# Three loops for three sizes of expert, router weights held still, and norms sent by chunk

## The chip, the core and the metric

The kernel runs on one core of one Trainium2 chip, as one launch. The metric is the time on the device in microseconds (us). Before the change it is 1818.53 us, the median of three runs (1818.48 to 1818.73). Names used below: PE is TensorE (matmuls) and PEld its loads of stationary tiles, DVE is VectorE, ACT is ScalarE, POOL is GpSimd, SP is SyncE, which issues most DMAs.

## The reference

One decoder step of two layers for 256 prompt tokens and 8 x 4 sample tokens, which share all weights (D = 1024, fp32). Layer 0 mixes by attention and a recurrent rule and then has a dense SwiGLU (width 2816). Layer 1 has a pooling mixer and then a mixture of 8 experts, of which each token takes the best two. Every sub-layer reads `rms_norm(x, g) * (1 + scale) + shift` and adds `gate * f(...)` to x; shift, scale and gate come from a condition vector, one for the prompt and one for each sample sequence. The part that matters here:

```
logits = einsum('btd,de->bte', h, router_w) + router_b
top_v, top_i = top_k(logits, 2);  gates = softmax(top_v)
y = sum over e of combine[..., e] * swiglu(h, wg[e], wu[e], wd[e])     # width 3584
```

288 tokens take 576 places. Worked out from the reference's own inputs, experts 0 to 7 get 42, 28, 174, 137, 65, 37, 43 and 50 of them. Each expert has 44 MB of weights.

## The kernel before

The program is written out by hand, one block per engine, and engines meet at semaphores. Activations lie with features on partitions: `xT`, `hT` are [128, 8 chunks, 288 tokens]. All matmuls go through the helper `mm` (L1128), so the trace names them by tiles. An fp32 matmul of the program appears in the trace as two LDWEIGHTS and two MATMULs.

Norms. For each of the four norms ACT squares, PE sums, and ACT takes the root (`root`, L1859 and L1860), which gives `rstd`. DVE then runs `mean_of` (L2220: all of hT = xT * rstd at once) and `modulated` (L2228, L2229: gain and shift of the samples; L2232: gain and shift of the prompt, chunk by chunk, each chunk raising `h_ready`, on which PE waits).

Router. PE multiplies with the tokens stationary and the 8 router columns moving (L1795 on), then turns all of hT into rows of tokens (L1806), then ranks the chosen places. DVE adds the bias to the logits (L2663), picks the top two, numbers the places (`moe_number`) and computes a plan (`moe_plan`): which expert runs in which turn, of which kind, with which columns. The plan is written as one word per turn, from which each engine takes bits in `slot_of_plan`.

Experts. An expert is heavy above 64 tokens and light otherwise. Heavy ones keep weights stationary and stream tokens, 144 columns (MID) or 176 (CAP); light ones keep 64 tokens stationary and stream weights. Expert 0 runs first; then the heavy ones in order of falling load, each paired with a light one, round by round; then the remaining light ones. An expert has 4 rounds. A round uses six tiles of a ring (gate, up and down, in two parts, 11 MB in all), and SP loads each tile again as soon as PE has used it, so the ring holds one round ahead at most. On PE all rounds are one loop (`moe_tensor`, L930): inside it, if the turn holds a heavy expert, `heavy_round` in one of two copies (`by_kind`, L923), and if it holds a light one, `light_round`; after the loop `heavy_rows` turns the result. ACT and DVE have loops of the same shape. ACT's queue also holds the copies for the adaLN projections (`ada`) and for the token rows.

Of the kernel before, what the change touches and what calls it, by code (L numbers as in the profile page):

```python
# [10 lines left out]
ALU = mybir.AluOpType  # L11
# [20 lines left out]
CAP, MID, HALF = 176, 144, 64  # L32
# [156 lines left out]
class Named:  # L189
# [5 lines left out]
    def __call__(self, name):  # L195
        if name not in self.made:
# [8 lines left out]
               "mix_ready exts_zero ext_done picked top_ready placed planned numbered weighted y2 y0 y1"),  # L205
    "scalar": ("siluc c_copied lf_exp lf_ln wl_tanh gl_sigmoid kk_squared kk_rooted qk_squared qk_rooted "
               "so_copied fst_copied gn_squared gn_rooted gate_spread top_exped scaled2 scaled0 scaled1"),
    "tensor": ("c_turned vec_turned vec2_turned lf_turned last_turned um_mm so_mm fst_mm route_mm rank_mm"),
    "gpsimd": ("vrow_zero silucT_zero last_zero lf_spread hats s0t_scaled tables_zero pad_zero"),
# [75 lines left out]
def build_program(nc, a, y_p, y_s, k_p, k_s, v_p, v_s, lf_p, lf_s, st_p, st_s, sh_p, sh_s, pool_p, pool_s):  # L285

    ctx = ExitStack()
    with ctx:
# [34 lines left out]
        routerw = sb("routerw", [P, DC, NE])  # L323
# [139 lines left out]
        small = sb("small", [P, 64])  # L463

# [75 lines left out]
        at_seq = R.cut(ITEMS, ITEMS)  # L540
        assert R.at <= 3 * HW, R.at
# [183 lines left out]
        def heavy_rows(pe, k, heavy, done):  # L725
# [3 lines left out]
            for at, b in ((0, 0), (P, 2)):  # L729
                w = min(P, k - at)  # L730
                for c in range(DC):
# [3 lines left out]
                    if c % 4 == 3:  # L735
                        m.then_inc(s("moe_rows"), 1)

        def slot_of_plan(engine, i):

            word = engine.value_load(plan[0:1, bass.ds(i, 1)], min_val=0, max_val=4095)  # L740
            parts = []
            for at, top in ((0, 1), (1, 1), (2, 1), (3, 1), (4, 15), (8, 15)):
                parts.append(engine.snap((word >> at) & top, min_val=0, max_val=top))
            return parts

        def take_tokens(act, i):

            held, _, _, both, x, _ = slot_of_plan(act, i)
# [30 lines left out]
        def scalar_items(act):  # L779

            B = banks.tiles
            with act.Fori(0, ITEMS) as i:
                held, many, light, both, x, heavy = slot_of_plan(act, i)
# [7 lines left out]
                def rows_copied(k):  # L791
                    act.wait_ge(*after("rows_out", 32 * x))
                    act.wait_ge(s("moe_rows"), 4 * heavy + 1)
                    act.activation(yrow[:, 0, 0:512], B[0][:, :], ACT.Copy)
# [3 lines left out]
                def rows_stored(k):  # L798
                    act.dma_start(slab[bass.ds(row, P), :], yrow[:, 0, :]).then_inc(s("rows_out"), 16)
                    act.dma_start(slab[bass.ds(row + P, k - P), :], yrow[0:k - P, 1, :]).then_inc(s("rows_out"), 16)  # L800

                with act.If(held + light > 0):
                    with act.Fori(0, ROUNDS) as r:
                        first = act.snap(ROUNDS * x + r, min_val=0, max_val=ROUNDS * ITEMS)
                        R = act.snap(first + r * both, min_val=0, max_val=ROUNDS * ITEMS)
                        with act.If(held > 0):
                            by_kind(act, many, lambda k: scalar_heavy(act, R, k))
                            with act.If(r == ROUNDS - 1):
                                by_kind(act, many, sums_out)
# [5 lines left out]
                    with act.If(held > 0):  # L815
                        by_kind(act, many, rows_copied)
# [8 lines left out]
                    with act.If(held > 0):  # L825
# [4 lines left out]
                        by_kind(act, many, rows_stored)  # L830
# [31 lines left out]
        def vector_items(dve):  # L862

            B = banks.tiles
            with dve.Fori(0, ITEMS) as i:
                held, many, light, both, x, heavy = slot_of_plan(dve, i)
# [10 lines left out]
                def rows_copied(k):  # L877
                    dve.wait_ge(*after("rows_out", 32 * x))
                    dve.wait_ge(s("moe_rows"), 4 * heavy + 2)
                    dve.tensor_copy(yrow[:, 0, 512:D], B[1][:, :])  # L880
# [2031 lines left out]
```

## Time and profile before

| | |
|---|---|
| median of three runs | 1818.53 us |
| the profiled execution's own time | 1820.28 us |
| its span, first to last instruction | 1818.4 us |
| PE busy / PEld busy | 1672.1 / 1229.0 us |
| DVE / ACT / POOL busy | 357.4 / 229.9 / 91.4 us |
| DMA, mean over the span | 264 GB/s |
| mean granted clock of TensorE | 0.956 of full speed |

The page's fourth part follows the last instruction back: 79% of the span is matmuls of L1128. The stages are the start and layer 0's mixer (to about 390 us), the dense SwiGLU (396 to 672), the pooling mixer (674 to 712), norm 3, router and plan (712 to 776), and the experts (776 to 1791); the rest is the combination of expert rows. Rows of a timeline are: start in us, busy us, engine, line, operation, output <- input, shapes, count, and in brackets the idle time before it and who ended it.

### The profile page before, as it was taken

The page shows a single profiled execution, that of the slowest core. Times are in us where ns is not written, and L with a number is a line of the kernel's source. Part 1 is how long each engine was busy: PE and PEld are TensorE (multiplying, and loading weights), DVE is VectorE, ACT ScalarE, POOL GpSimd, SP SyncE. Part 2 cuts the span into 40 slices and gives each one's busy share as a digit, 9 for nine tenths or more (in the row PEclk, how much of TensorE's full clock was granted, in tenths as well). Part 3 has the DMA queues.
Part 4 walks back from the last instruction along what each step waited for, and adds up shares of the span by engine and source line. Part 5 has one row for each costly group of instructions (what it writes and reads, how often), then busy time and mean ns, then how long its engine had stood idle before and what let it go on. Part 6 is the DMA issues. An engine that isn't in the chain of part 4 may idle for free.

```text
span 1818.4 us, 28152 instructions
## 1 busy us (share of the span) xinstructions
PE 1672.1 (92%) x11184; PEld 1229.0 (68%) x11185; DVE 357.4 (20%) x752; ACT 229.9 (13%) x458; POOL 91.4 (5%) x142
## 2 busy tenths in 40 slices
PE   5999899889999998887999999999999999999873
PEld 3677676667777765632769788688779778876321
DVE  2225753520111137600000000100000000001002
ACT  2114333210000012200100000100000100000001
POOL 5000420100000004000000000000000000000001
PEclk8999899799999998898999999999999999999987
DMA  9762234742653467079968879899999989999994
GB/s 337 260 239 93 86 94 98 244 153 93 231 185 139 162 231 255 2 274 387 393 241 328 325 266 336 317 316 386 349 340 368 345 317 342 384 349 339 394 387 178
DMA packets 234962, 480.19 MB, mean 264 GB/s; under 512 B 16319, under 2 KB 90435, under 8 KB 234755
## 3 DMA queue, kind: packets, MB, share of 16 engines
q1 hardware_dynamic: 229259, 470.47, 72.0%
q0 software_dynamic: 4080, 5.44, 1.0%
q10 hardware_dynamic: 1552, 3.28, 0.5%
q8 instruction: 52, 0.85, 0.2%
q14 instruction: 19, 0.16, 0.0%
HBM read 472.13 MB, written 7.38 MB: 264 GB/s over the span
## 4 chain that ended last, share of the span: by engine, by line
PE 80%; DMA 6%; DVE 5%; SPq 4%; issue 2%; ACT 1%; ACTq 0%; DVEq 0%
PE bank L1128 79%; DMA ring<-in_moe_w_up 5%; SPq L2821 1%; SPq L2828 1%; SPq L2803 1%; SPq L2813 1%; DMA ring<-in_w_in 1%; DVE wide L2220 0%; DVE wide L2645 0%; DMA ring<-in_state_rwkv 0%; PE bank L734 0%; PE bank L1322 0%; DVE wide L2236 0%; DVE ring L2503 0%; ACT other L767 0%
## 5 line engine op out<-in xcount | busy, mean ns | idle before, releaser
L1128 PE MATMUL bank<-wide,ring 128*128 128x144 f32 (+4 forms) x4560 | 688.1, 318 | 16.8 <-issue 7.1
L1128 PEld LDWEIGHTS bank<-wide,ring 128*128 128x128 f32 (+2 forms) x4560 | 609.4, 184 | 100.5 <-issue 31.5
L1128 PE MATMUL bank<-ring 128*64 128x512 f32 (+4 forms) x1824 | 296.3, 480 | 40.1 <-DMA ring<-in_moe_w_up 26.8
L1128 PE MATMUL bank<-other,ring 128*128 128x144 f32 (+3 forms) x1760 | 269.4, 321 | 0.0
L1128 PEld LDWEIGHTS bank<-other,ring 128*128 128x128 f32 (+1 forms) x1760 | 245.6, 187 | 23.2 <-issue 4.2
L1128 PEld LDWEIGHTS bank<-ring 128*64 128x64 f32 (+2 forms) x1824 | 120.5, 150 | 196.5 <-issue 187.7
L1128 PE MATMUL bank<-ring,other 128*64 128x512 f32 x560 | 128.0, 596 | 8.4 <-ACT other L767 8.4
L840 DVE TENSOR_TENSOR other<-other,bank 64x512 f32<-64x512 f32 (+1 forms) x40 | 24.5, 612 | 441.9 <-ACT other L764 441.9
L1128 PEld LDWEIGHTS bank<-ring,other 128*64 128x64 f32 x560 | 38.4, 137 | 75.4 <-issue 64.3
L858 DVE TENSOR_TENSOR other<-other,bank 128x288 f32<-128x288 f32 (+3 forms) x48 | 20.9, 436 | 339.2 <-PE bank L1128 313.1
L1128 PEld LDWEIGHTS bank<-const,other 64*128 64x128 f32 (+3 forms) x624 | 54.9, 166 | 36.6 <-issue 30.3
L764 ACT ACTIVATE other<-bank 64x512 f32<-64x512 f32 (+1 forms) x40 | 21.6, 540 | 394.5 <-PE bank L1128 382.6
L1128 PE MATMUL bank<-const,other 64*128 64x64 f32 (+4 forms) x624 | 62.4, 264 | 0.9 <-DVE other L840 0.6
L777 ACT ACTIVATE other<-bank 128x288 f32<-128x288 f32 (+3 forms) x48 | 18.9, 396 | 350.1 <-PE bank L1128 331.5
L1838 ACT ACTIVATE other<-bank 128x512 f32<-128x512 f32 (+6 forms) x71 | 35.5, 527 | 154.1 <-PE bank L1128 128.3
L1128 PE MATMUL bank<-ring,silucT 128*32 128x512 f32 x384 | 48.9, 637 | 5.7 <-DMA ring<-in_ada_w 5.7
L2782 POOL TENSOR_TENSOR small<-const 128x1 f32<-128x1 f32 x1 | 0.2, 192 | 1061.5 <-DMA expert_rows<-ring 1061.5
L2598 DVE TENSOR_TENSOR other<-other,bank 128x288 f32<-128x288 f32 x22 | 10.0, 454 | 163.5 <-PE bank L1128 163.5
L2119 ACT ACTIVATE other<-bank 128x288 f32<-128x288 f32 x22 | 9.0, 410 | 214.6 <-PE bank L1128 214.6
L767 ACT ACTIVATE other<-bank 128x256 f32<-128x256 f32 (+1 forms) x40 | 14.3, 357 | 157.1 <-PE bank L1128 157.1
L1128 PE MATMUL bank<-other 128*128 128x288 f32 (+3 forms) x128 | 31.9, 426 | 2.2 <-DVE wide L1095 1.1
L1128 PE MATMUL bank<-wide,const 128*128 128x288 f32 (+1 forms) x82 | 26.3, 461 | 6.4 <-DVE wide L2236 2.4
(364 smaller groups left out, 848.2 us busy)
## 6 DMA issues: line engine op xcount, KB each, us to landing
ring<-in_moe_w_gate SPq DMA_DIRECT2D x32, 2048.0 KB, 8.4
ring<-in_moe_w_up SPq DMA_DIRECT2D x32, 2048.0 KB, 12.8
ring<-in_moe_w_down SPq DMA_DIRECT2D x32, 2048.0 KB, 16.7
ring<-in_ada_w SPq DMA_DIRECT2D x24, 2048.0 KB, 10.5
ring<-in_moe_w_gate SPq DMA_DIRECT2D x32, 1536.0 KB, 11.1
ring<-in_moe_w_up SPq DMA_DIRECT2D x32, 1536.0 KB, 14.8
ring<-in_moe_w_down SPq DMA_DIRECT2D x32, 1536.0 KB, 16.5
ring<-in_w_in SPq DMA_DIRECT2D x5, 2048.0 KB, 9.1
```

The source lines that it names most:

```text
L764: act.activation(sg[0:HALF, part, 0:P * n], B[part][HALF:P, 0:P * n], ACT.Silu).then_inc(s("moe_silu"), 2)
L767: act.activation(eaT_few[:, j0:j0 + n, :], B[TURN + part][:, 0:n * HALF].rearrange("p (j q) -> p j q", j=n), ACT.Copy).then_inc(s("moe_sil ...
L777: act.activation(sg[:, p % 2, 0:w], B[2 * (p % 2)][:, 0:w], ACT.Silu).then_inc(s("moe_silu"), 3 if p == 3 else 1)
L840: dve.tensor_tensor(ea[0:HALF, part, 0:P * n], sg[0:HALF, part, 0:P * n], B[part][0:HALF, 0:P * n], ALU.mult)\
L858: dve.tensor_tensor(eaT[:, 2 * p:2 * p + n, 0:k], sg[:, p % 2, 0:n * k].rearrange("p (c q) -> p c q", c=n), B[2 * (p % 2) + 1][:, 0:n * k] ...
L1128: return pe.matmul(out, lhsT, rhs, start=start, stop=stop, skip_group_check=True)
L1838: me.give(act.activation(out, in_, ACT.Copy), sem)
L2598: do(TT(ffact[:, i % 2, n % 4, :], ffsilu[:, n % 2, :], banks[f"up{n}"][:, 0:N], ALU.mult), s("act_ready"))
L2803: sp.dma_start(dst, src).then_inc(s(f"slot{place_of(g)}"), 16)
L2813: sp.dma_start(dst, src).then_inc(s("small_loaded"), 16)
L2821: return sp.value_load(pages[0:1, NPG * q + j:NPG * q + j + 1], min_val=0, max_val=a["cache_fox_k"].shape[1] - 1)
L2828: sp.dma_start(dst, src).then_inc(s(sem), 16)
```

## The change

- A third heavy kind, LOW: a heavy expert with at most 96 tokens runs with 96 columns. The plan gets one more bit (4 more DVE operations), `by_kind` a third branch on PE, ACT and DVE. With 96 columns `heavy_rows` turns one block of rows and the stores are two halves of 96 rows.
- PE's loop over the rounds moves inside the kinds: a light expert alone has its own loop, which comes first, and each heavy kind has a loop with a heavy and a light round in it. The three waits at the head of a round are done once per turn.
- The router's weights, padded to 32 columns (a POOL memset at the start, on which SP waits), become the stationary operand; four chunks go to four column groups of the bank, DVE copies the partial sums, and a second small matmul (`fold`) adds them up. The turning of hT into rows is split around this.
- Norms 1 to 3: DVE scales the samples first, by gain before the root is there; the prompt is done by chunk in one operation (x * gain * rstd, `h_scaled`), and ACT adds the shift (`shifted`) and raises `h_ready`. ACT does all eight chunks before what stood behind the root in its queue.

On PE at the router ("routerw", "wide" hold weights and hT; "const" the identity and the fold; "low" the picked places), before:

```order
L1128 MATMUL bank<-const,modT 128x128 x8
L1128 MATMUL bank<-routerw,wide 128x8 x16
L1128 MATMUL bank<-routerw,wide 32x8 x8
L1806 MATMUL bank<-const,wide 128x128 x16
L1806 MATMUL bank<-const,wide 32x128 x8
L1128 MATMUL bank<-low,const 128x8 x3
```

and after, at the same place:

```order
L1156 MATMUL bank<-const,modT 128x128 x8
L1156 MATMUL bank<-wide,routerw 32x288 x8
L1833 MATMUL bank<-const,wide 128x128 x4
L1156 MATMUL bank<-const,wide 128x8 x2
L1156 MATMUL bank<-const,wide 32x8
L1833 MATMUL bank<-const,wide 128x128 x12
L1156 MATMUL bank<-low,const 128x8 x3
```

The 24 router matmuls became 8 and 3, and of the 24 token transposes 4 stand ahead of the fold, 12 behind it and 8 behind the rank matmuls ("low").

On PE in the experts' loop, at the end of a heavy round of the 176 kind ("other,ring" is the down projection), before:

```order
L1128 MATMUL bank<-other,ring 128x176 x32
L707 REGISTER_ALU
L1128 MATMUL bank<-other,ring 128x176 x24
L925 UNCONDITIONAL_BRANCH
L693 REGISTER_ALU x2
L693 ISA
L693 REGISTER_ALU
L693 ISA
L696 ISA
L1128 MATMUL bank<-wide,ring 128x144 x32
```

and after:

```order
L1156 MATMUL bank<-other,ring 128x176 x32
L709 REGISTER_ALU
L1156 MATMUL bank<-other,ring 128x176 x24
L963 COMPARE_AND_BRANCH
L674 ISA
L675 ISA
L1156 MATMUL bank<-ring 64x512 x16
```

What follows the 176 code in the program was the 144 code, over which the branch goes; now it is the light round of the same loop ("ring", 512 columns).

On ACT behind the root of norm 2 ("rstd"; L2128 copies pooled rows, L1838 is the copy helper), before:

```order
L1860 ACTIVATE rstd<-rstd 128x288 [waits act_chain]
L2128 ACTIVATE other<-bank 128x32x15 [waits vector_once,pb_mm] x2
L1838 ACTIVATE other<-bank 128x512 [waits folded,ada_mm] x4
L1838 ACTIVATE other<-bank 48x512 [waits hl_mm] x2
L1838 ACTIVATE other<-bank 128x512 [waits folded,ada_mm] x2
```

and after:

```order
L1898 ACTIVATE rstd<-rstd 128x288 [waits act_chain]
L1910 ACTIVATE wide<-wide,modT 128x256 [waits h_scaled] x8
L2176 ACTIVATE other<-bank 128x32x15 [waits vector_once,pb_mm] x2
L1876 ACTIVATE other<-bank 128x512 [waits folded,ada_mm] x4
L1876 ACTIVATE other<-bank 48x512 [waits hl_mm] x2
```

Eight shifts, each waiting for DVE's chunk, came in ahead of the pooled rows and the adaLN copies.

The diff, cut to its core:

```diff
-CAP, MID, HALF = 176, 144, 64
+CAP, MID, LOW, HALF = 176, 144, 96, 64
...
-        def by_kind(engine, many, body):
+        def by_kind(engine, many, low_, body):
 
             with engine.If(many > 0):
                 body(CAP)
             with engine.Else():
-                body(MID)
+                with engine.If(low_ > 0):
+                    body(LOW)
+                with engine.Else():
+                    body(MID)
...
             with pe.Fori(0, ITEMS) as i:
-                held, many, light, both, x, heavy = slot_of_plan(pe, i)
-
-                with pe.If(held + light > 0):
+                held, many, light, both, x, heavy, low = slot_of_plan(pe, i)
+
+                def heavy_item(k):
                     with pe.Fori(0, ROUNDS) as r:
                         first = pe.snap(ROUNDS * x + r, min_val=0, max_val=ROUNDS * ITEMS)
-                        pe.wait_ge(s("xe_ready"), 2 * i + 2)
-                        pe.wait_ge(*after("out_act", 3 * heavy))
-                        pe.wait_ge(*after("out_dve", 3 * heavy))
                         turn = pe.snap(first + r * both, min_val=0, max_val=ROUNDS * ITEMS)
-                        with pe.If(held > 0):
-                            by_kind(pe, many, lambda k: heavy_round(pe, mm, turn, k, heavy))
+                        heavy_round(pe, mm, turn, k, heavy)
                         with pe.If(light > 0):
                             light_round(pe, mm, turn + both)
-                    with pe.If(held > 0):
-                        by_kind(pe, many, lambda k: heavy_rows(pe, k, heavy, ROUNDS * x + ROUNDS + ROUNDS * both))
+                    heavy_rows(pe, k, heavy, ROUNDS * x + ROUNDS + ROUNDS * both)
+
+                with pe.If(held + light > 0):
+                    pe.wait_ge(s("xe_ready"), 2 * i + 2)
+                    pe.wait_ge(*after("out_act", 3 * heavy))
+                    pe.wait_ge(*after("out_dve", 3 * heavy))
+                    with pe.If(held < 1):
+                        with pe.Fori(0, ROUNDS) as r:
+                            turn = pe.snap(ROUNDS * x + r, min_val=0, max_val=ROUNDS * ITEMS)
+                            light_round(pe, mm, turn)
+                    with pe.Else():
+                        by_kind(pe, many, low, heavy_item)
...
+            do(TS(alive, load, float(LOW), None, ALU.is_le))
+            do(TT(at_low, at_seq, spread(alive, 1, ITEMS), ALU.mult))
+            do(dve.tensor_reduce(slot_low, at_low, AX.X, ALU.add))
...
+            do(STT(slot_kind, slot_low, 4096.0, slot_kind, ALU.mult, ALU.add))
...
-            b = banks.open(pe, "route", (s("logits"), 3))
-            for blk, (t0, w) in enumerate(BLK):
-                for c in range(DC):
-                    if blk == 0:
-                        pe.wait_ge(s("h_ready"), 3 * DC + c + 1)
-                    last = mm(b[0:w, NE * blk:NE * (blk + 1)], hT[:, c, t0:t0 + w], routerw[:, c, :], c == 0, c == DC - 1)
+            b = banks.open(pe, "route", once("part_copied"))
+            for c in range(DC):
+                pe.wait_ge(s("h_ready"), 3 * DC + c + 1)
+                last = mm(b[32 * (c % 4):32 * (c % 4) + 32, 0:N], routerw[:, c, :], hT[:, c, :], c < 4, c >= 4)
             last.then_inc(once.give("route_mm"), 1)
...
+            rows_of_h(0)
+            pe.wait_ge(*once("part_copied"))
+            b = banks.open(pe, "logit", (s("logits"), 3))
+            for blk, (t0, w) in enumerate(BLK):
+                last = mm(b[0:w, NE * blk:NE * (blk + 1)], router_part[:, t0:t0 + w], K("fold")[:, 0:NE], True, True)
+            last.then_inc(once.give("logit_mm"), 1)
+            for n in range(1, 4):
+                rows_of_h(n)
...
             last.then_inc(once.give("rank_mm"), 1)
+            rows_of_h(4)
+            rows_of_h(5)
...
+            def shifted(i):
+
+                shift = modT[i // 2][:, 24 * (i % 2):24 * (i % 2) + 8, :]
+                for c in range(DC):
+                    act.wait_ge(s("h_scaled"), DC * (i - 1) + c + 1)
+                    v = hT[:, c, 0:NP]
+                    me.give(act.activation(v, v, ACT.Identity, bias=shift[:, c, 0:1]), s("h_ready"))
...
+                if i:
+                    hs = by_seq(hT[:, :, NP:N])
+                    do(TT(hs, by_seq(xT[:, :, NP:N]), spread(gainT[i][:, :, 1:9], 3, NT), ALU.mult))
                 dve.wait_ge(s("rooted"), i + 1)
-                do(TT(hT[:, :, :], xT[:, :, :], spread(rstd[:, :], 1, DC), ALU.mult))
+                if i == 0:
+                    do(TT(hT[:, :, :], xT[:, :, :], spread(rstd[:, :], 1, DC), ALU.mult))
...
+                    if i:
+                        me.give(STT(v, xT[:, c, 0:NP], gainT[i][:, c, 0:1], rstd[:, 0:NP], ALU.mult, ALU.mult), s("h_scaled"))
+                        continue
...
             dve.wait_ge(*once("route_mm"))
+            do(dve.tensor_copy(router_part, banks["route"][:, 0:N]), once.give("part_copied"))
+            dve.wait_ge(*once("logit_mm"))
```

## Rows read from the trace of the kernel before

**Rows 1.** The page's first part: engine busy us (share of the span) xinstructions

```profile
PE 1672.1 (92%) x11184; PEld 1229.0 (68%) x11185; DVE 357.4 (20%) x752; ACT 229.9 (13%) x458; POOL 91.4 (5%) x142
```

**Rows 2.** PE's groups by form: shapes xcount | busy us, mean ns | idle before

```profile
L1128 PE MATMUL bank<-wide,ring 128*128 128x144 f32 x1792 | 223.3, 288 | 4.3 <-issue 4.3
L1128 PE MATMUL bank<-ring 128*64 128x512 f32 x640 | 156.1, 644 | 39.0 <-DMA ring<-in_moe_w_up 25.6 <-issue 13.4
L1128 PE MATMUL bank<-wide,ring 128*128 128x176 f32 x896 | 134.7, 313 | 2.9 <-issue 2.9
```

**Rows 3.** Stretches: us, busy PE PEld DVE ACT POOL, clock, DMA share, GB/s

```profile
1028.71:1099.84 71.13, 70.71 (x444) 58.15 (x442) 3.82 (x7) 3.50 (x8) 0.00 (x0) 1.00 0.85 310
1494.03:1556.20 62.17, 61.75 (x444) 49.26 (x442) 3.58 (x7) 3.32 (x8) 0.00 (x0) 1.00 0.97 353
1427.00:1686.00 259.00, 251.91 (x1796) 201.08 (x1795) 19.39 (x38) 16.95 (x40) 0.00 (x0) 0.99 0.96 348
1710.62:1738.86 28.24, 22.16 (x106) 9.33 (x107) 1.91 (x3) 1.79 (x4) 0.00 (x0) 0.93 1.04 390
```

**Rows 4.** PE's timeline in a round of the last pair

```profile
1494.03 27.71 PE L1128 MATMUL bank<-wide,ring 128*128 128x144 f32 x224
...
1535.39 10.96 PE L1128 MATMUL bank<-ring 128*64 128x512 f32 x56
```

**Rows 5.** PEld's timeline: runs of loads whose matmuls are short

```profile
682.82 1.86 PEld L1128 LDWEIGHTS bank<-const,other 128*128 128x128 f32 x16 [0.84 <-issue]
...
788.50 0.96 PEld L1128 LDWEIGHTS bank<-const,other 64*128 64x128 f32 x8 [0.60 <-issue]
...
794.40 0.74 PEld L1128 LDWEIGHTS bank<-const,other 64*128 64x128 f32 x6 [0.81 <-issue]
```

**Rows 6.** PE's timeline at the experts' start and behind branches

```profile
775.91 12.66 PE L1128 MATMUL bank<-ring 128*64 128x512 f32 x56 [7.72 <-issue]
...
933.79 13.93 PE L1128 MATMUL bank<-ring 128*64 128x512 f32 x56 [3.48 <-issue]
...
1430.19 29.37 PE L1128 MATMUL bank<-wide,ring 128*128 128x144 f32 x224 [2.14 <-issue]
```

**Rows 7.** DMA queues from 925 to 936 us: packets, MB, share

```profile
q8 instruction: 1, 0.02, 0.6%
```

**Rows 8.** DVE's timeline around norm 1

```profile
373.55 0.48 DVE L2236 SCALAR_TENSOR_TENSOR wide<-bank,modT,wide 128x256 f32<-128x256 f32 x1 [2.94 <-PE bank L1128]
...
391.86 2.56 DVE L2220 TENSOR_TENSOR wide<-wide,rstd 128x2304 f32<-128x2304 f32 x1 [2.33 <-ACT rstd L1860]
394.46 0.42 DVE L2228 TENSOR_TENSOR wide<-wide,gainT 128x256 f32<-128x256 f32 x1
...
395.38 2.67 DVE L2232 TENSOR_SCALAR wide<-wide,gainT,modT 128x256 f32<-128x256 f32 x8
```

**Rows 9.** PE's timeline behind norm 1

```profile
395.94 6.37 PE L1128 MATMUL bank<-wide,ring 128*128 128x288 f32 x16 [6.97 <-DVE wide L2232]
```

**Rows 10.** The page's groups: an ACT pass over 256 columns, mean ns behind busy

```profile
L767 ACT ACTIVATE other<-bank 128x256 f32<-128x256 f32 (+1 forms) x40 | 14.3, 357 | 157.1 <-PE bank L1128 157.1
```

**Rows 11.** Timeline of PE, then DVE, at the pooling mixer

```profile
682.84 1.93 PE L1128 MATMUL bank<-const,other 128*128 128x9 f32 x16
...
696.42 2.19 PE L1128 MATMUL bank<-wide,other 128*128 128x288 f32 x8
...
703.84 0.48 DVE L2236 SCALAR_TENSOR_TENSOR wide<-bank,modT,wide 128x256 f32<-128x256 f32 x1
```

**Rows 12.** DVE's timeline from norm 3 to the plan

```profile
715.75 2.56 DVE L2220 TENSOR_TENSOR wide<-wide,rstd 128x2304 f32<-128x2304 f32 x1 [1.42 <-ACT rstd L1860]
...
727.85 0.30 DVE L2663 TENSOR_TENSOR low<-bank,routerb 128x8 f32<-128x8 f32 x3 [5.91 <-PE bank L1128]
...
734.31 0.17 DVE L989 COPY low<-bank 128x8 f32<-128x8 f32 x1 [3.71 <-PE bank L1128]
...
747.06 0.28 DVE L1045 TENSOR_TENSOR low<-low 128x121 f32<-128x121 f32 x1
```

More of the change, by code:

```diff
@@ L322, in build_program @@
         fbias = sb("fbias", [H, 1])
-        routerw = sb("routerw", [P, DC, NE])
+        routerw = sb("routerw", [P, DC, 32])
         routerb = sb("routerb", [P, NE])
@@ L746, in take_tokens @@
         def take_tokens(act, i):
-            held, _, _, both, x, _ = slot_of_plan(act, i)
+            held, _, _, both, x, _, _ = slot_of_plan(act, i)
             at = act.value_load(plan[0:1, bass.ds(x + COL * NPLAN, 1)], min_val=0, max_val=2 * N)
@@ L782, in scalar_items @@
             with act.Fori(0, ITEMS) as i:
-                held, many, light, both, x, heavy = slot_of_plan(act, i)
+                held, many, light, both, x, heavy, low = slot_of_plan(act, i)
                 def sums_out(k):
@@ L798, in rows_stored @@
                 def rows_stored(k):
+                    if k <= P:
+                        for p in range(2):
+                            act.dma_start(slab[bass.ds(row, k), 512 * p:512 * (p + 1)], yrow[0:k, 0, 512 * p:512 * (p + 1)])\
+                                .then_inc(s("rows_out"), 16)
+                        return
                     act.dma_start(slab[bass.ds(row, P), :], yrow[:, 0, :]).then_inc(s("rows_out"), 16)
@@ L865, in vector_items @@
             with dve.Fori(0, ITEMS) as i:
-                held, many, light, both, x, heavy = slot_of_plan(dve, i)
+                held, many, light, both, x, heavy, low = slot_of_plan(dve, i)
                 def sums_out(k):
@@ L1037, in moe_plan @@
             do(STT(kind_of[:, NE:ITEMS], load[:, NE:ITEMS], 0.0, kind_of[:, NE:ITEMS], ALU.is_gt, ALU.mult))
-            slot_kind, slot_light, seq, hseq, heavies = (slot_of[:, row, :] for row in range(5))
+            slot_kind, slot_light, seq, hseq, heavies, slot_low = (slot_of[:, row, :] for row in range(6))
             places = K("iota")[:, 0:ITEMS]
@@ L1109, in moe_sync @@
             with sp.Fori(1, ITEMS) as i:
-                held, _, light, both, x, _ = slot_of_plan(sp, i)
+                held, _, light, both, x, _, _ = slot_of_plan(sp, i)
                 with sp.If(held + light > 0):
@@ L2688, in _ @@
             me.step(pool.memset(silucT[:, :, :], 0.0), once.give("silucT_zero"))
+            me.step(pool.memset(routerw[:, :, :], 0.0), once.give("routerw_zero"))
             for dst, src in vector_rows()[1]:
```

57 lines of the change are left out of this document (37 added, 20 removed).

## The prediction

> **What bounds the kernel now.** I read the page's busy line first: PE works for 92% of the span [rows 1], so time is to be had only where PE's own work shrinks or its waits go. Then the groups of matmuls by form [rows 2], which tell which kinds of expert really ran. One fp32 matmul of the program shows as two MATMULs. A heavy expert needs (112 hidden + 56 down) x 4 rounds x 2 = 1344 of them, 896 in the hidden part: 1792 rows at 144 columns are two experts, 896 at 176 are one. A light expert has 128 with 512 columns in hidden part 0: 640 rows are five. That agrees with the counts of the reference's inputs (42, 28, 174, 137, 65, 37, 43, 50): 174 ran at 176, 137 and 65 at 144. Only the expert with 65 changes kind; it has the lowest load of the heavy ones, so it runs in the last of three pairs of a heavy and a light expert, from 1427 to 1686 us.
>
> Third, the stretches [rows 3]. A light round by itself lasts 28.24 us with DMA at a share of 1.04 and 390 GB/s: it is bound by its 11.01 MB. A round of a pair moves twice that, which at 390 GB/s takes 56.5 us, but it lasts 71.1 us (176) and 62.2 us (144) with PE busy nearly throughout. The pairs are bound by PE, the lone light experts by DMA; this ranks every term below.
>
> **The 96-column kind.** In a round of the last pair the 336 MATMULs of the heavy expert take 1535.39 - 1494.03 = 41.36 us, 123.1 ns each [rows 4]. What are 96 columns worth? No row has them with a full 128x128 fp32 stationary tile. From below: time per MATMUL over the whole groups is 223.3/1792 = 124.6 ns at 144 and 134.7/896 = 150.3 at 176 [rows 2], 0.80 ns a column, so 85 ns at 96 if columns alone count. From above: 123, no gain. Between them stand the weight loads. Sixteen loads of 128 columns whose matmuls have only 9 columns take 1.86 us; with 64 columns eight take 0.96 and six 0.74 us [rows 5]. Two more cost 0.22 us, eight more 0.90: 110 to 112 ns each. A load of 128 columns thus repeats every 111 ns however short its matmul is, and each MATMUL here has a load of its own. I take 111: 336 x 12 ns = 4.0 us a round, 16.0 us over four. The round becomes 58.2 us, still above the 56.5 us of its weights, so PE keeps all of it. If columns alone counted, DMA would become the bound; its slack from 1427 to 1686 us is 259 x (1 - 348/390) = 27.9 us, the most that this edit can give.
>
> The Trainium skill is divided here. "TensorE: Matmul & The Clock Gate", section "Back-to-back issue gap", prices an isolated matmul by its columns plus a constant, which leads to the second case below; its section "LDWEIGHTS (loading the stationary operand)" prices a load by its columns over 1.2, an estimate of 106.7 ns for 128, which would make the term 22 us. The trace has 111 ns for the load, and that value stands.
>
> **Loops by kind.** PE's program held heavy 176, heavy 144 and then one light round in one loop; a light round of the 176 pair was reached by a jump over the 144 code. The first such jump shows as 3.48 us idle ("issue") and a light hidden part of 13.93 us, against 10.96 us in a later round [rows 4, 6]; one instruction block arrives in that stretch [rows 7]. The light code now follows its heavy code, so up to 3.5 + 3.0 = 6.5 us go in a pair bound by PE; I take 5. The first light expert started after 7.72 us of "issue" [rows 6], with a jump over both heavy kinds; the light loop now stands first. I take 2.5 us of the 3.5 that one such jump costs.
>
> Against this, the code between experts spreads out. From the order, the matmuls of the loop grow from 2 x 168 + 53 + 32 to 3 x 168 + 4 x 53 + 40. The end of the loop and the start of the next kind are far jumps, made when nothing is queued on PE but eight or sixteen transposes. Switching experts now costs 2.14 us of idle, and once 1.6 us of slow first matmuls (29.37 against 27.71) [rows 4, 6]. Three switches stand ahead of a PE-bound pair: light to 176, to 144, to 96. I charge one block of 3.5 us at each, 10.5 us; bounds 0 and, with three blocks and a slow restart of 3 us each, 40. The switch to the last light expert is hidden behind its DMA.
>
> Hoisting PE's three waits out of the round costs nothing: they were met before round 0. Rows of the 96 kind need 8 transposes and two smaller stores, under 1 us.
>
> **Norms by chunk.** Before, DVE scales all of hT (2.56 us), treats the samples twice (0.42 each) and then sends chunks at 0.33 us; PE starts 395.94 - 391.86 = 4.1 us after rstd [rows 8, 9]. After, the first sample step is done while ACT takes the root; behind it stand 2 x 0.46, then STTs of 256 columns at about 0.48 (as the residual's STT [rows 8]) and an ACT pass of 0.36 [rows 10] with about 0.3 for handovers: first chunk after 2.1 us. Norm 1 gains 2.0 us (bounds 0 and 2.2), since the dense FF behind it is all PE. ACT's table load for Silu moves behind its eight shifts, still under PE's first gate tile.
>
> At norm 2 the last chunk is ready after 0.92 + 3.84 + 0.5 = 5.3 us instead of the 6.2 that norm 1 shows (395.38 + 2.67 - 391.86 [rows 8]), 0.9 us early for DVE's pooling chain. But ACT's queue holds the copies that PE's adaLN folds wait for, and they now stand behind the eight shifts: the fold at 682.84 us moves some 5.4 us, PE idles and restarts slowly, and the pool matmuls of 696.42 [rows 11] come near 703, when DVE's residuals, at 703.84 before, could have started 0.9 us earlier [rows 11]. I book a loss of 1.0 us (from -0.9 to +3).
>
> At norm 3 the router is the target. Before: DVE starts at 715.75 and gets its logits at 727.85, 12.1 us later, the last 5.91 of them idle behind PE [rows 12]. After: last chunk at 5.3 us, the last two of 16 MATMULs 1.1, DVE's copy 0.5, fold matmuls about 1.6: 8.5 us, so 3.6 us early. The rank matmuls no longer stand behind all 24 token transposes and gain another 1 to 1.8 us for DVE's 734.31 [rows 12]. The plan then grows by four small operations, about 1.0 us with gaps (one of that kind takes 0.28 [rows 12]), on the path to the second gather. Net 4.0 us, bounds 1 and 5.4. The new memset of routerw lies under SP's first loads and costs nothing.
>
> **Sum.** -16.0 - 5.0 - 2.5 + 10.5 - 2.0 + 1.0 - 4.0 = -18.0 us. The profiled execution took 1820.28 us (span 1818.4 [rows 1], 1.9 outside); 1820.28 - 18.0 = 1802.3, and as the runs' median, 1818.53, lies 1.75 below that execution, I forecast 1800.5 us.
>
> **Rivals.**
> Columns alone set the pace at 96 (about 85 ns). For it: 144 and 176 do follow their columns [rows 2]. Against: three streams of short matmuls at 111 ns [rows 5]. The pair then runs at DMA's pace and the term is 28 instead of 16: 1788.5 us.
>
> Far jumps cost more than they save, ending slower. At each of the three switches PE misses the loop's end, its head and the next kind: 3 x 3.5 + 3 = 13.5 us, 40 in all instead of 10.5, and 1830 us. For it: the one clear miss in the trace costs 6.5 us [rows 4, 6], and the matmuls in the loop grew by four fifths. Against: a switch already holds a jump back and one forward, and costs 2.14 us [rows 6]. It turns the sign from 9.5 us a switch. The Trainium skill's "Runtime: NRT & Kernel Launch", section "Instruction fetch mechanics", says that a taken branch outside what is held forces a fetch, and that PE holds 2048 instructions; four instructions to a matmul make some 1,600 before and 2,900 now, an estimate by which this rival grows likelier than rows alone make it.
>
> The last pair's gain is eaten by the ring: DMA there already works 0.97 of the time [rows 3], and if frees come too late to lift it above 353 GB/s, the 16 us shrink to about 3: 1813 us. Against: 390 GB/s whenever PE waits.
>
> The new kind never runs, were the load at 64 or over 96: the term goes, 1816.5 us. Two heavy groups at 144 [rows 2] and the counts speak against it.
>
> **How the numbers follow.** Forecast 0.66, columns alone 0.14, jumps 0.07, ring 0.09, kind unused 0.04. A change under 0.2%, 3.6 us, can't be told from none. The forecast's own spread is about 10 us either way (jumps 0 to 20, the rest within bounds). The range 1784 to 1815 takes in columns alone with cheap jumps, and the ring, and leaves out the heavy jumps. Faster: the first two cases and most of the ring, 0.87; same 0.07 (ring, unused kind); slower 0.06.
>
> **What would show it.** The last pair's heavy hidden part at 96 columns near 25 us for 224 MATMULs (111 ns; 19 if columns alone), its round near 58 us with DMA near 380 GB/s. The first light round of the 176 pair without idle before it. "Issue" idle at the switches: 5 to 6 us each as forecast, over 9 for the rival. Logits some 8.5 us after DVE's first step of norm 3; norm 1's first matmul near 2.1 us after rstd; pool matmuls later against the end of the FF. Wrong would be a light round in the pairs that grows, blocks fetched in every round, or two groups still at 144.

## The result, and the profile after

The changed kernel takes 1852.94 us (median of 4 runs, 1852.54 to 1853.99) against 1818.63 for the kernel before: ratio 1.0188, 95% interval 1.0171 to 1.0206. It is 34 us slower where 18 us faster were forecast, and outside the range. The profiled execution has a span of 1850.9 us.

The page's first part, after (engine busy us, share of the span, instructions), beside [rows 1]:

```profile
PE 1657.0 (90%) x11150; PEld 1212.4 (66%) x11151; DVE 352.8 (19%) x756; ACT 237.9 (13%) x481; POOL 89.7 (5%) x143
```

PE works 15 us less than before, and the span is 32.5 us longer: the loss is idle time of PE. PE's groups by form (busy, mean ns | idle before), beside [rows 2], tell what kind of idle:

```profile
L1156 PE MATMUL bank<-ring 128*64 128x512 f32 x640 | 156.2, 645 | 44.6 <-issue 23.3 <-DMA ring<-in_moe_w_up 21.3
L1156 PE MATMUL bank<-wide,ring 128*128 128x176 f32 x896 | 136.9, 316 | 7.5 <-issue 7.5
L1156 PE MATMUL bank<-wide,ring 128*128 128x144 f32 x896 | 113.1, 290 | 24.2 <-issue 24.2
L1156 PE MATMUL bank<-wide,ring 128*128 128x96 f32 x896 | 102.8, 278 | 20.0 <-issue 20.0
```

The new kind ran (896 at 96). Each heavy kind begins with one long "issue", time in which PE waited for nothing that the profile shows; it stands at a switch, the step from one expert or pair to the next. Summed over all forms, "issue" idle was 21.6 us before and is 76.0 now. PE's timeline at the start of the experts, at the first light round of the 176 pair, and at the four switches, beside [rows 6]:

```profile
765.06 13.55 PE L1156 MATMUL bank<-ring 128*64 128x512 f32 x56 [3.61 <-issue]
875.16 35.81 PE L1156 MATMUL bank<-wide,ring 128*128 128x176 f32 x224 [7.55 <-issue]
...
927.61 10.96 PE L1156 MATMUL bank<-ring 128*64 128x512 f32 x56
...
1188.93 29.96 PE L1156 MATMUL bank<-wide,ring 128*128 128x144 f32 x224 [24.17 <-issue]
...
1462.78 27.08 PE L1156 MATMUL bank<-wide,ring 128*128 128x96 f32 x224 [19.97 <-issue]
...
1720.33 13.78 PE L1156 MATMUL bank<-ring 128*64 128x512 f32 x56 [19.67 <-issue]
```

Before, the third of them is the last line of [rows 6], and the other three are:

```profile
879.93 33.67 PE L1128 MATMUL bank<-wide,ring 128*128 128x176 f32 x224 [2.87 <-issue]
...
1176.23 27.70 PE L1128 MATMUL bank<-wide,ring 128*128 128x144 f32 x224 [2.14 <-issue]
...
1685.86 10.96 PE L1128 MATMUL bank<-ring 128*64 128x512 f32 x56 [2.19 <-issue]
```

So 62.0 us are new. What moves in them is code. It comes in packets of 16 KB, blocks of 256 instructions: the trace has 40 packets up to the experts for the 10,218 instructions that PE runs there. The queue that carries PE's instructions (packets, MB, share; the view of [rows 7]) from 1164 to 1192 us, the switch to 144, in the kernel before:

```profile
q8 instruction: 1, 0.02, 0.2%
```

And in the changed kernel, seven packets for one; the first starts at 1166.7 us, 1.9 us into the idle, the last at 1188.8, as the matmuls begin again:

```profile
q8 instruction: 7, 0.11, 2.1%
```

The stretches add up to the span's 32.5 us:

| from, to | before | after | difference |
|---|---|---|---|
| start of the experts | 775.91 | 765.06 | -10.9 |
| first light expert, to 176 | 104.0 | 110.1 | +6.1 (idle +4.7) |
| pair at 176, to the next | 296.3 | 313.8 | +17.5 (idle +22.0, jump to the light round -6.5, slow first matmuls +2.1) |
| pair at 144, to the next | 254.0 | 273.9 | +19.9 (idle +17.8, slow first matmuls +2.3) |
| last pair, to the light expert | 255.7 | 257.6 | +1.9 (idle +17.5, rounds -14.7, 8 transposes fewer -0.9) |
| last light expert, to the end | 132.5 | 130.6 | -2.0 |

### The profile page after: what moved, and what is told of

It reads as the page before. It is cut to its first block, busy times and chain, and to the rows that moved or that the text cites. A ratio compares the mean times of both kernels' runs of the same rounds, so it can differ in the third digit from the quotient of the medians.

```text
span 1850.9 us, 27999 instructions
## 1 busy us (share of the span) xinstructions
PE 1657.0 (90%) x11150; PEld 1212.4 (66%) x11151; DVE 352.8 (19%) x756; ACT 237.9 (13%) x481; POOL 89.7 (5%) x143
## 4 chain that ended last, share of the span: by engine, by line
PE 81%; DMA 6%; issue 5%; SPq 3%; DVE 3%; ACT 2%; ACTq 0%; DVEq 0%
PE bank L1156 80%; DMA ring<-in_moe_w_up 4%; DMA ring<-in_ada_w 1%; SPq L2884 1%; SPq L2891 1%; SPq L2865 1%; DMA ring<-in_state_rwkv 0%; ACT other L771 0%; ACT L1898 0%; PE bank L738 0%; DVE ring L2562 0%; PE bank L1350 0%; SPq L2915 0%; ACT wide L1910 0%; DVE wide L2740 0%
## 5 line engine op out<-in xcount | busy, mean ns | idle before, releaser
L1156 PE MATMUL bank<-wide,ring 128*128 128x288 f32 (+5 forms) x4560 | 682.9, 317 | 59.0 <-issue 51.7
L1156 PE MATMUL bank<-other,ring 128*128 128x176 f32 (+4 forms) x1760 | 264.6, 318 | 0.0
L1156 PEld LDWEIGHTS bank<-other,ring 128*128 128x128 f32 (+1 forms) x1760 | 240.8, 188 | 23.3 <-issue 4.2
L870 DVE TENSOR_TENSOR other<-other,bank 128x352 f32<-128x352 f32 (+5 forms) x48 | 19.5, 407 | 379.7 <-PE bank L1156 379.7
L768 ACT ACTIVATE other<-bank 64x512 f32<-64x512 f32 (+1 forms) x40 | 21.6, 541 | 393.6 <-PE bank L1156 393.6
L781 ACT ACTIVATE other<-bank 128x352 f32<-128x352 f32 (+5 forms) x48 | 17.9, 373 | 390.9 <-PE bank L1156 390.9
## 6 DMA issues: line engine op xcount, KB each, us to landing
ring<-in_ada_w SPq DMA_DIRECT2D x24, 2048.0 KB, 10.5
```

The lines of the kernel that those rows point to most:

```text
L768: act.activation(sg[0:HALF, part, 0:P * n], B[part][HALF:P, 0:P * n], ACT.Silu).then_inc(s("moe_silu"), 2)
L781: act.activation(sg[:, p % 2, 0:w], B[2 * (p % 2)][:, 0:w], ACT.Silu).then_inc(s("moe_silu"), 3 if p == 3 else 1)
L870: dve.tensor_tensor(eaT[:, 2 * p:2 * p + n, 0:k], sg[:, p % 2, 0:n * k].rearrange("p (c q) -> p c q", c=n), B[2 * (p % 2) + 1][:, 0:n * k] ...
L1156: return pe.matmul(out, lhsT, rhs, start=start, stop=stop, skip_group_check=True)
```

## Experiments

Theory J: the idle is code that PE fetches for its jumps. The loop over the experts grew from some 1,710 instructions (counted in the compiled program) to 3,090, and a switch jumps to the loop's end, back to its head and out to a kind. Rivals: a wait (W), for the new kind's rows and sums or, in the first run, for something of the early part (norms, router), and the number of jumps whatever the size (N).

**1. Parts apart.** The early part alone; two kinds in loops of their own; the third kind in the old single loop; the third kind present but never chosen.

> The norms by chunk and the stationary router alone; the experts as in the kernel before (one loop, two kinds). Theory J (the loss of 34 us sits in the switches between experts, where PE's longer loop has to fetch its code again by several jumps): the experts start about 6.7 us earlier (775.9 to 769; the rest of the 10.9 us that the whole change gained there was PE's shorter idle at the first expert), every switch keeps the idle of before (7.7, 2.9, 2.1, 2.1, 2.2 us), and the time is about 1812. Rival W (something in the early part holds the experts up, through a semaphore or the queue of ACT or DVE): switches of 5 us or more here too, and 1818 or slower.

> The whole change, but engines know only the kinds 176 and 144: the expert with 65 tokens runs at 144 columns, in loops by kind. PE's loop over experts has some 2,150 instructions here, 3,100 in the changed kernel, 1,700 in the kernel before. Theory J, size decides: the switches of 24 and 20 us shrink to somewhere between 3 and 15, and the time comes to 1835 to 1855, though the 15.6 us of the 96 columns are given up. Rival N (the number of jumps decides, whatever the size): the same 7.5, 24, 20 and 20 us, so 1852.9 + 15.6 = 1868. Rival W (the new kind's rows and semaphores make PE wait): 2 to 3 us a switch, about 1812 - 3 = 1809.

```diff
# two kinds: in by_kind
-                with engine.If(low_ > 0):
-                    body(LOW)
-                with engine.Else():
-                    body(MID)
+                body(MID)
```

> The whole change with the third kind, but PE's round is that of before: one loop, the kinds chosen inside the round, one copy of the light round behind them, waits inside the round; some 2,450 instructions. Theory J with blocks held wherever they lie: a pair uses its own heavy code and the light code, about 950 instructions, so rounds run without stalls after the first, each new kind and its first light round cost one or two fetches (3.5 to 7 us), and the time is 1818.6 - 6.7 (early part) - 15.6 (columns) plus 0 to 10, that is 1796 to 1806. Theory J with one unbroken stretch of code held: every round jumps over 1,300 instructions and back, two fetches or more in each of the 12 rounds of the pairs, above 1880. Rival W: the switches stay at 20 to 24 us, about 1835.

> The whole change, with the code of the third kind in all engines, but the plan marks no expert as low, so the expert with 65 tokens runs at 144 columns. Theory J (the code's length): PE's instructions are as many as in the changed kernel, switches of about 20 us stay, and the time is 1852.9 + 15.6 = 1868 (within 6). Rival W (waits of the low kind's rows and sums): its switches go back to 2 to 3 us; at least the 20 us before the last light expert go, and the time is near 1848 or, if all three go, 1810 to 1830.

```diff
# never chosen: in the plan
-            do(TS(alive, load, float(LOW), None, ALU.is_le))
+            do(TS(alive, load, 0.0, None, ALU.is_le))
```

Measured: 1848.6, 1857.6, 1963.9 and 1868.2 us (before: 1817.7). The unused kind still idles long at the last three switches (24.3, 24.8 and 11.8 us, 60.9 in all, where the changed kernel has 63.8), so the new kind's waits are out. Two kinds gained little (20.1, 19.6, 11.9): size in the form I gave it, with a price between 3 and 15 us, missed at two switches and by 2.6 us in time; N missed at the third and by 10. The single loop with three kinds was worst: a pair uses some 950 of its 2,450 instructions, yet the rounds at 144 and 96 stall. PE's timeline of that kernel, a third round at 176 without idle, and a second and a third round at 144 that begin with it:

```profile
1021.07 33.68 PE L1150 MATMUL bank<-wide,ring 128*128 128x176 f32 x224
...
1247.09 29.84 PE L1150 MATMUL bank<-wide,ring 128*128 128x144 f32 x224 [7.33 <-issue]
...
1331.30 30.39 PE L1150 MATMUL bank<-wide,ring 128*128 128x144 f32 x224 [19.83 <-issue]
```

From 780 to 1800 us it fetches 74 packets, the changed kernel 30, the kernel before 10. So neither form of theory J fits whole. With blocks kept wherever they lie, the rounds at 144 and 96 should not stall; with one unbroken stretch kept, those at 176 should, since each jumps over the code of two kinds, but no packet for PE comes from 930 to 1165 us. What PE keeps over a jump stays open. The Trainium skill, "Runtime: NRT & Kernel Launch", section "Instruction fetch mechanics", says that what an engine holds is a queue filled in sequence, no cache, and that a taken branch to a target outside the window it holds forces a fetch. The stalls at 144 and 96 agree with that; the rounds at 176 do not, and the measurement decides.

The first run was the surprise. Its expert code is that of the kernel before, instruction for instruction, and it lost 31 us: W's number came out there, J's 1812 did not. PE's timeline at its last two switches and at a round between:

```profile
1440.36 29.88 PE L1129 MATMUL bank<-wide,ring 128*128 128x144 f32 x224 [12.22 <-issue]
...
1510.98 30.40 PE L1129 MATMUL bank<-wide,ring 128*128 128x144 f32 x224 [6.20 <-issue]
...
1715.58 13.79 PE L1129 MATMUL bank<-ring 128*64 128x512 f32 x56 [12.27 <-issue]
```

What differs in PE's program is its place: PE runs 51 instructions fewer ahead of the loop (10,167 in place of 10,218 in the traces).

**2. Place.** The loop's first instruction put at a chosen slot of a block of 256 instructions (16 KB, the size of one packet), in the kernel before and in the early part alone; and, for the price of a fetch, the changed kernel with a quarter of the weights' bytes.

```diff
-            with pe.Fori(0, ITEMS) as i:
+            with nc.Fori(0, ITEMS, engines=[pe.engine], head_slot={pe.engine: 0}) as i:
```

> The kernel before, and nothing changed but the address at which PE's loop over the experts begins: its first instruction is put at slot 0 of a block of 256, the unit in which the trace shows code being fetched (52 packets for PE's 11,900 instructions). Theory G (position on the grid of blocks): the loop of 1,710 instructions covers 7 blocks, PE holds them all with one more, and nothing is fetched after the first pass through each kind: idle at the switches 2 to 3 us as before, 1815 to 1822. Rival D (the position means nothing; the early part of the change held the experts up by its data or its queues): the same 1815 to 1822; this kernel tells only together with the next.

> The kernel before again, the loop's first instruction at slot 176, so that the same 1,710 instructions cover 8 blocks. Theory G: with the block that is fetched ahead behind the loop's end they no longer fit, head and kind are fetched again at the later switches, as in the kernel with the early part alone: 10 to 13 us idle at the switch to the second expert at 144 and to the last light one, some 6 to 10 us in a round; 1840 to 1860. Rival D: 1815 to 1822.

> The norms by chunk and the stationary router with the experts as before (which took 1848.6 alone), and the loop's first instruction at slot 0. Theory G: the 12.2, 6.2 and 12.3 us of idle at and after the last two switches go, and the time is that of before less the early part's 6.7 us, 1809 to 1814. Rival D: 1845 to 1852 as without the slot.

```diff
# a quarter of the bytes
-                sp.dma_start(moe_tile(kind, part), src).then_inc(loaded(kind, part), 16)
+                few = 1 if kind == "down" else 2
+                sp.dma_start(moe_tile(kind, part)[:, 0:few], src[:, 0:few]).then_inc(loaded(kind, part), 16)
```

> The changed kernel, each load of expert weights cut to a quarter of its bytes (the rest of the tile keeps old values, so this leaves out most of the weights); PE's program is the same. Theory Q (a block of code queues behind the weights on the same DMA engines): the idle of 24, 20 and 20 us at the last three switches falls to 9 to 14 each. Rival L (the fetches' own latency, one after the other): it stays at 18 to 24. Either way the two light experts lose their waits for weights (some 8 us a round).

Measured: 1821.7, 1826.1, 1817.7 and 1797.9 us. Place is shown: the early part goes from 1848.6 to 1817.7 at slot 0, with "issue" idle of 21.7 us in place of 49.6 and 10 packets in place of 22. So W and D are out; the idle went as theory G said, though the time missed its 1809 to 1814. PE's timeline there at the last two switches:

```profile
1428.45 29.37 PE L1129 MATMUL bank<-wide,ring 128*128 128x144 f32 x224 [2.14 <-issue]
...
1684.12 12.65 PE L1129 MATMUL bank<-ring 128*64 128x512 f32 x56 [2.19 <-issue]
```

Slot 176 was to repeat the bad place in the kernel before, but that kernel loses only 4.3 us between slots 0 and 176, by one stall of 7.15 us, not the 25 to 40 that I expected. So G missed there: the slot of the loop's head alone does not set the price, and what else does was not found. At equal place the early part is worth 1821.7 - 1817.7 = 4.0 us. With a quarter of the weights' traffic the three large switches idle 18.2, 13.2 and 13.5 us in place of 24.2, 20.0 and 19.7: Q holds at two of them, L at the first. So a quarter to a third of the price goes with the weights' traffic. Most of the rest looks like fetches made one after the other: at the switch to 144 the first packets start at 1166.7, 1172.5 and 1180.0 us, and with a quarter of the traffic at 1148.5, 1152.1 and 1156.9, still some 4 us apart.

**3. No far jumps.** All edits kept, PE's code laid out in the order in which the experts come; then norm 2 put back; the early part with norm 2 put back; the changed kernel at slot 0.

```diff
-            with pe.Fori(0, ITEMS) as i:
...
+            with pe.While(lambda: place() < ITEMS):
+                light_items()
+                heavy_items(CAP, 3, 3)
+                heavy_items(MID, 4099, 1)
+                heavy_items(LOW, 4099, 4097)
+                light_items()
```

Each of the five is a loop that runs while the plan's word for the next expert has its kind (mask and value are the two numbers), around the rounds of the changed kernel.

> The changed kernel with all its edits, but PE's code for the experts is laid out in the order in which the experts come: light, 176, 144, 96, light again, each a loop of its own that runs while the next expert is of its kind, and one loop around the five. A switch then goes on to the code behind it instead of back to a common head and out to a kind. It is the longest code of all (some 3,390 instructions, against 3,090 in the changed kernel). Theory J (a switch costs what its jumps fetch): idle of 2 to 4 us at each of the four switches instead of 7.6, 24.2, 20.0 and 19.7, and 1790 to 1800. Rival S (length alone decides): as slow as the changed kernel, 1853 or more. Rival W (the new kind's waits): 20 us stay at the switches to and from it, 1835.

> The kernel of the run before with norm 2 as in the kernel before (scale, samples, chunks on DVE, no shifts on ACT); norms 1 and 3 stay by chunk. Theory A (ACT's eight shifts stand ahead of the copies that PE's folds wait for): the 4.8 us that norm 2 lost come back, and DVE's residuals start 4 to 5 us earlier; 3 to 5 us faster than the run before. Rival: the light expert behind it is bound by its weights and gives 1 to 3 of them back, so 1 to 3 us faster, or the same.

```diff
# norm 2 as before
-            shifted(2)
...
-                if i == 0:
+                if i % 2 == 0:
```

> The early part alone with the loop at slot 0 (which took 1817.7), norm 2 as in the kernel before. Theory A: the experts start 4 to 5 us earlier than there (769.7), about 765, and the time is 1812 to 1815. Rival: experts start earlier, but the light expert's rounds, bound by their weights, give it back: 1816 to 1818.

> The changed kernel with the first instruction of PE's loop at slot 0 of a block. Theory J: a loop of 3,090 instructions covers more than 12 blocks wherever it begins; the switches stay at about 20 us and the time at 1845 to 1860. Rival P (position alone is at fault, as with the early part): the idle goes and the time falls to 1800 or less.

Measured: 1794.2 (ratio 0.9865, 0.985 to 0.988), 1789.9 (0.984, 0.9827 to 0.9854), 1811.5 (0.9965, 0.9951 to 0.9978) and 1824.7. The longest code of all, 3,390 instructions, is 58.7 us faster than the changed kernel, so length alone (S) and the new kind's waits (W) are out; and since ACT and DVE keep the loops of the changed kernel, theirs are not the cause. PE's timeline of it at the start and the four switches:

```profile
771.08 12.78 PE L1193 MATMUL bank<-ring 128*64 128x512 f32 x56 [4.93 <-issue]
875.25 33.67 PE L1193 MATMUL bank<-wide,ring 128*128 128x176 f32 x224 [2.79 <-issue]
1165.66 27.70 PE L1193 MATMUL bank<-wide,ring 128*128 128x144 f32 x224 [2.95 <-issue]
1420.26 28.32 PE L1193 MATMUL bank<-wide,ring 128*128 128x96 f32 x224 [2.98 <-issue]
1663.67 13.62 PE L1193 MATMUL bank<-ring 128*64 128x512 f32 x56 [4.28 <-issue]
```

It fetches 16 packets from 780 to 1800 us, but 13 of them only after the matmuls behind a switch have begun, and the last three when PE's work is done. Norm 2 put back gives 4.3 us here and 6.2 in the early part alone. At slot 0 the changed kernel's switches cost less without going, against both forecasts:

```profile
1179.11 29.52 PE L1156 MATMUL bank<-wide,ring 128*128 128x144 f32 x224 [14.76 <-issue]
1441.36 27.29 PE L1156 MATMUL bank<-wide,ring 128*128 128x96 f32 x224 [8.81 <-issue]
1695.14 12.49 PE L1156 MATMUL bank<-ring 128*64 128x512 f32 x56 [15.67 <-issue]
```

**4. What a switch pays for.** The code in order at another slot; a prefetch hint for the loop's back jump; the code in order with the third kind never chosen; then, since the hint also shifts code by one instruction, the shift alone and the hint at slot 0.

> The fastest kernel so far (loops in the order of the experts, norm 2 as before; 1789.9), with the first instruction of that code put at slot 176 of a block. Theory J (the place on the grid of blocks counts only through what jumps have to fetch): without far jumps it counts for nothing, 1786 to 1794 and idle of 2 to 5 us at the switches. Rival P (the place counts by itself, by where the rounds' own loops cross a block): 5 us or more away from 1789.9, with idle inside rounds.

```diff
# the hint
-            with pe.Fori(0, ITEMS) as i:
+            with nc.Fori(0, ITEMS, engines=[pe.engine], hint_back_edge=True) as i:
```

> The changed kernel with a prefetch hint for the back jump of PE's loop over the experts, given as the first instruction of each turn. Theory J (end of the loop, head and kind are fetched one after the other): if the hinted head is kept over the four rounds, one fetch of the three goes, and each of the last three switches loses 5 to 8 of its 24, 20 and 20 us: 1830 to 1840. Rival H (the hint's block is overwritten in the rounds, 250 us long, or is held for nothing): 1848 to 1858, as without it.

> The fastest kernel so far (1789.9) with the third kind in the code but no expert marked for it, so the expert with 65 tokens runs at 144 columns. By the forecast's 111 ns a MATMUL the 96 columns are worth 16.0 us: 1805 to 1807. Rival C (columns alone count, and the pair then runs at the pace of its weights): the round with 96 columns in the traces took 58.5 us, not 56.5, so this is already out for the round, and the run should show no more than 17. Rival R (the ring takes some of it back in the last light expert): 10 to 13 us, 1800 to 1803.

```diff
# the shift alone
+            pe.nop(nofuse=True)
             with pe.Fori(0, ITEMS) as i:
```

> The changed kernel with one no-op on PE ahead of its loop over the experts, which shifts the loop by one instruction. Theory P1 (place decides, and one instruction is enough to take the loop's head over the end of a block): switches of about 15, 9 and 15 us as at slot 0, and 1822 to 1830. Rival H (the hint did it): 24, 20 and 20 us as built, 1848 to 1857.

> The changed kernel with the loop's first instruction at slot 0 and the hint for the back jump. Theory P1: the hint adds nothing to the slot, 1822 to 1828. Rival H: the head's fetch goes here too, another 4 to 8 us at each of the last three switches, 1805 to 1815.

Measured: 1790.9, 1827.0, 1806.2, 1853.1 and 1825.3 us. Code in order does not mind its place (1789.9 and 1790.9). The hint saves 26 us in the changed kernel. PE's timeline of it:

```profile
1179.44 29.43 PE L1156 MATMUL bank<-wide,ring 128*128 128x144 f32 x224 [14.90 <-issue]
1441.73 27.18 PE L1156 MATMUL bank<-wide,ring 128*128 128x96 f32 x224 [8.95 <-issue]
1694.10 13.07 PE L1156 MATMUL bank<-ring 128*64 128x512 f32 x56 [14.38 <-issue]
```

The shift by one instruction does nothing, so theory P1 fell there and it is the hint (the no-op stands ahead of the loop and the hint in it, so the two shifts are not quite the same); at slot 0 the hint adds nothing, as P1 forecast and H did not, so the gains of slot and hint do not add. From 1164 to 1192 us the changed kernel fetches seven packets, five at slot 0, four with the hint and two in order. Which block each one is stays open, as the packets carry no address; so does why a stall of 9 to 15 us is left and what slot and hint share.

With the third kind unused the kernel in order takes 16.3 us more, near the 16.0 of the forecast by luck: that kernel must jump over the unused code to its last light expert, and idles 10.71 us there in place of 4.32; without the switches the stretch of the last pair takes 251.6 us in place of 239.1 (1407.28 to 1669.61 less 10.71, and 1416.50 to 1659.89 less 4.32).

## Why the prediction was wrong, step by step

**What bounds the kernel** held: PE's work fell and only its idle rose.

**The 96-column kind** held. PE's timeline, one round, beside [rows 4]:

```profile
1523.11 25.25 PE L1156 MATMUL bank<-wide,ring 128*128 128x96 f32 x224
...
1560.80 10.96 PE L1156 MATMUL bank<-ring 128*64 128x512 f32 x56
...
1581.61 25.25 PE L1156 MATMUL bank<-wide,ring 128*128 128x96 f32 x224
```

336 MATMULs in 37.69 us are 112 ns each, where 111 were read from [rows 5]. The round takes 58.5 us (forecast 58.2): 14.7 us in four against a term of 16.0, and 12.6 by the pair of runs, since there the first round restarts slowly (28.3 in place of 25.25). The trace of the last pair rules out "columns alone", "kind unused" and "the ring".

**Loops by kind, the gains** held: the light round of the 176 pair follows without idle (-6.5, forecast -5), the first light expert starts after 3.61 in place of 7.72 us (-4.1, forecast -2.5).

**The far jumps are the step that failed.** I charged "one block of 3.5 us" at each of three switches, 10.5 us, bounds 0 and 40, and called the fourth switch hidden. The three got 4.7, 22.0 and 17.8 us of new idle, 44.5 in all, and the fourth, charged at nothing, 17.5: 62.0 together. The fourth showed nearly in full, for PE's stall comes ahead of work for which the weights are already there, and the last light expert's stretch won back only 2.0 us. Laying the code out without far jumps gave 58.7 us back. Three things were wrong in the price. I read 3.48 us off one miss of the kernel before [rows 6, 7]; its packet started at 930.2 us, while the matmuls ahead of it ran until 930.3, so it had been asked for under them, whereas at the switch to 144 the first packet starts 1.9 us into the idle. I counted one block, whereas several are fetched there, most of them one after the other (seven packets). And I took the kernel before as proof that a loop holds, whereas the same expert code behind the early part loses 31 us. The rival of heavy jumps had the mechanism and a chance of 0.07; its 40 us for the three switches come near their 44.5, spread otherwise, but it left out the fourth as well. Its sign, idle over 9 us, showed at three of the four switches. I let one cheap switch in a loop of 1,710 instructions outweigh it. The Trainium skill, "Runtime: NRT & Kernel Launch", "Instruction fetch mechanics", whose rule I had set beside that rival, says that PE holds 2048 instructions. The runs agree in the direction: a loop of 1,710 could run without fetches behind its first passes, one of 3,090 fetched at every switch.

**Norm 1** held: the first matmul follows DVE's first step behind rstd by 391.34 - 389.25 = 2.1 us (forecast 2.1; before 4.1 [rows 8, 9]). DVE's, then PE's timeline:

```profile
389.25 0.43 DVE L2282 TENSOR_TENSOR wide<-wide,rstd 128x256 f32<-128x256 f32 x1 [1.87 <-ACT rstd L1898]
```

```profile
391.34 7.02 PE L1156 MATMUL bank<-wide,ring 128*128 128x288 f32 x21 [4.99 <-ACT wide L1910]
```

**Norm 2** had the right mechanism and too small a size: booked at 1.0 (to 3), it cost 4.3 and 6.2 us in the two pairs of runs. PE's timeline, beside [rows 11]:

```profile
682.50 3.55 PE L1156 MATMUL bank<-const,other 128*128 128x9 f32 x16 [4.78 <-ACT other L1876]
685.99 6.51 PE L1156 MATMUL bank<-ring,silucT 128*32 128x512 f32 x32
...
700.57 4.61 PE L1156 MATMUL bank<-wide,other 128*128 128x288 f32 x18
```

The fold waits for ACT's copy behind the shifts, as said. I had not priced what follows: 32 adaLN matmuls behind the stall take 6.51 us in place of 3.64, since the granted clock was 0.55 (685.99 to 692.40 us), near the lower of its two levels, behind 4.78 us of idle; before, it was 1.00 (684.70 to 688.30). In the run without the norm-2 edit the later matmuls up to the gather are shorter too (rank 2.07 against 2.73 us).

**Norm 3 and router** held: logits 722.32 - 715.36 = 7.0 us after DVE's first step (forecast 8.5, before 12.1 [rows 12]). The whole early part, forecast at -5.0, gave -4.0 at equal place, and 1811.5 - 1821.7 = -10.2 without the edit of norm 2.

So the other terms came within some 5 us of their size, and the sum's error of 52 us is nearly that of one term, 62.0 in place of 10.5.

## What to carry to other kernels

Before a branchy loop is made longer, count its instructions, and price each switch by every jump it makes with the engine's queue empty; a cheap switch in a short loop (2.14 us at 1,710 instructions) says nothing of a longer one (24.2 at 3,090). Lay code out in the order in which it runs, so that a switch goes on to what lies behind: here that, with norm 2 put back, turned +34 us into -28 (1789.9 against 1817.5, the fastest kernel of this study). When an edit far from a loop moves its time, compare it with the loop held at one slot before blaming the edit.

## What the runs showed of the hardware

An unchanged loop behind an early part shorter by 51 instructions cost 31 us, and slot 0 gave them back; yet the kernel before lost only 4.3 us when its loop was moved from slot 0 to 176. One prefetch hint on a back jump was worth 26 us, about as much as slot 0 (28), and nothing on top of it. In one loop of some 2,450 instructions the rounds at 176 fetched nothing after the first, while those at 144 and 96 stalled for 5 to 20 us. Fetches that run ahead of a straight stretch cost little: the code in order fetches 13 blocks behind its four switches and never idles for over 4.3 us at one.
